# Conv statistics of a two-branch encoder: channel blocks summed on VectorE, two matmuls instead of eight, behind another block

### What does this kernel compute?

```python
def layer(x, conv_hist, ...):
    h = x @ w_in
    u, v, ga, bv, bg, gb = split(h, 6 blocks of 512 columns)
    u = gelu(u); v = layer_norm(gelu(v), a_ln_g, a_ln_b)
    y_a = u * spatial_gating(v, a_ws, a_bias) * silu(ga)      # 128-position chunks, 8 heads
    a = bv * sigmoid(bg)
    c, new_hist = depthwise_causal_conv(conv_hist, a, b_conv_w, b_conv_b)   # width 31
    y_b = silu(layer_norm(c, b_ln_g, b_ln_b)) * silu(gb)
    y = concat(y_a, y_b) @ w_out
    return layer_norm(ALPHA * x + y, post_ln_g, post_ln_b), new_hist, v
```

### Which lines change?

ScalarE no longer writes a bf16 copy of the conv output, and its squares are written as f32. VectorE gets a new function, run behind the post norm of the unit before, that adds up the four channel blocks of the conv output and of the squares in f32 and writes the two sums as bf16. Each statistic is then one matmul on a sum instead of four on the blocks. On TensorE and on ScalarE, and in the ring of banks, the statistics of a prompt unit stand behind u instead of in front of it. On VectorE the shift of v's norm comes ahead of the rsqrt. The scratch tiles of the rsqrt and of the gating result move into the f32 tile of the squares.

```diff
@@ ring of banks @@
         for j in range(un.nj):
             pb.add((n, "v", j), "A")
+        for m in range(4):
+            pb.add((n, "u", m), "A")
         if n:
             pb.add((n, "mean", 0), "A")
             pb.add((n, "sq", 0), "D")
-        for m in range(4):
-            pb.add((n, "u", m), "A")
@@ tiles @@
-        cbf = sb("cbf", [128, 4, TT], BF16)
-        csq = sb("csq", [128, 4, TT], BF16)
+        csq = sb("csq", [128, 4, TT])
-        half = lambda t, h: t[:, 2 * h:2 * h + 2, :].rearrange("p m t -> p (m t)").bitcast(F32)
-        tmpd = [half(cbf, 0), half(cbf, 1), half(csq, 0), half(csq, 1)]
+        tmpd = [csq[:, m, :] for m in range(4)]
+        csum = csq[:, 1, :].bitcast(BF16).rearrange("p (b t) -> p b t", t=TT)
@@ TensorE @@
         def pe_stats(e, un):
-            for kind, src in [("mean", cbf), ("sq", csq)]:
+            for b, kind in enumerate(["mean", "sq"]):
                 key = (un.n, kind, 0)
                 pe_free(e, key)
-                e.wait_ge(s_ev["A"], pb.empty((un.n, "conv", 3)))
-                for m in range(4):
-                    ins = e.matmul(bank(key)[:, 0:un.T], lhsT=onesb[:], rhs=src[:, m, 0:un.T], start=(m == 0), stop=(m == 3))
-                ins.then_inc(s_grp, 1)
+                e.wait_ge(s_cadd, 6 * un.n + 5 + b)
+                e.matmul(bank(key)[:, 0:un.T], lhsT=onesb[:], rhs=csum[:, b, 0:un.T], start=True, stop=True).then_inc(s_grp, 1)
                     pe_v(e, un)
+                    pe_in_block(e, un, "u")
                     pe_stats(e, un)
-                    pe_in_block(e, un, "u")
                     pe_in_block(e, un, "ga")
@@ ScalarE @@
-                e.activation(out=csq[:, m, 0:T], in_=bank(key)[:, 0:T], func=AF.Square, bias=cbc(l, m), scale=1.0)
-                e.activation(out=cbf[:, m, 0:T], in_=bank(key)[:, 0:T], func=AF.Identity, bias=cbc(l, m),
+                e.activation(out=csq[:, m, 0:T], in_=bank(key)[:, 0:T], func=AF.Square, bias=cbc(l, m),
                              scale=1.0).then_inc(s_ev["A"], 1)
                 act_v(e, un)
+                act_u(e, un)
                 act_mean(e, un)
-                act_u(e, un)
                 act_vn(e, un)
@@ VectorE @@
+        def dve_csum(e, un):
+            n, T = un.n, un.T
+            c = lambda m: cT[:, m, 0:T]
+            q = lambda m: csq[:, m, 0:T]
+            acc = rstd_b[:, 0:T]
+            a0 = 6 * n
+            e.wait_ge(s_ev["A"], pb.empty((n, "conv", 1)))
+            e.tensor_tensor(out=acc, in0=c(0), in1=c(1), op=ALU.add).then_inc(s_cadd, 1)
+            e.tensor_tensor(out=q(0), in0=q(0), in1=q(1), op=ALU.add).then_inc(s_cadd, 1)
+            e.wait_ge(s_ev["A"], pb.empty((n, "conv", 2)))
+            e.wait_ge(s_cadd, a0 + 2)
+            e.tensor_tensor(out=acc, in0=acc, in1=c(2), op=ALU.add).then_inc(s_cadd, 1)
+            e.tensor_tensor(out=q(0), in0=q(0), in1=q(2), op=ALU.add).then_inc(s_cadd, 1)
+            e.wait_ge(s_ev["A"], pb.empty((n, "conv", 3)))
+            e.wait_ge(s_cadd, a0 + 4)
+            e.tensor_tensor(out=csum[:, 0, 0:T], in0=acc, in1=c(3), op=ALU.add).then_inc(s_cadd, 1)
+            e.tensor_tensor(out=csum[:, 1, 0:T], in0=q(0), in1=q(3), op=ALU.add).then_inc(s_cadd, 1)
                 if n:
                     dve_out(e, units[n - 1])
+                    dve_csum(e, un)
                     dve_vbn(e, un)
+                    dve_vshift(e, un)
                     dve_rstd(e, un)
-                    dve_vshift(e, un)
```

More of the change, by code:

```diff
@@ L216, in build_nc @@
         s_rs = sem("rs")
+        s_cadd = sem("cadd")
         s_cn = sem("cn")
@@ L269, in build_nc @@
         avb_f = [cT[:, l, :] for l in range(DEPTH)]
-        vbb = [csq[:, l, :] for l in range(DEPTH)]
+        vbb = [csq[:, l, 0:256].bitcast(BF16) for l in range(DEPTH)]
         junk = nt_a[:].bitcast(BF16).rearrange("p (b t) -> p b t", t=TT)
-        half = lambda t, h: t[:, 2 * h:2 * h + 2, :].rearrange("p m t -> p (m t)").bitcast(F32)
-        tmpd = [half(cbf, 0), half(cbf, 1), half(csq, 0), half(csq, 1)]
+        tmpd = [csq[:, m, :] for m in range(4)]
+        csum = csq[:, 1, :].bitcast(BF16).rearrange("p (b t) -> p b t", t=TT)
         ostage, avg_s, avb_s = tTt[0:NS, 0, :], tTt[0:NS, 1, :], tTt[0:NS, 2, :]
```

### What does the profiler show before the change?

The page is one execution under the profiler, slowest core; times in us unless marked ns, Lnnn a source line. Parts: engine busy times, 40 slices in busy tenths (PEclk is TensorE's granted clock), DMA queues, the critical chain, the costliest instruction groups (busy, mean ns, idle before and its releaser), DMA issues.

```text
span 2238.6 us, 42471 instructions; the slowest of 8 cores (2225.9 to 2238.6 us)
## 1 busy us (share of the span) xinstructions
PE 2125.1 (95%) x14062; PEld 984.5 (44%) x14256; DVE 1393.0 (62%) x2167; ACT 1093.4 (49%) x2007; POOL 873.4 (39%) x1269
## 2 busy tenths in 40 slices
PE   5799999999889999999999999999989999999995
PEld 2344444444434444444444444444444444444442
DVE  2366666676556666667576667666674666676666
ACT  1454545555445454555444455544454544555453
POOL 0234433443423444345344334424440443343344
PEclk9899999999999999999999999999999999999998
DMA  9766565455636645546997443544235434434331
GB/s 159 163 153 139 114 131 133 118 133 138 116 88 153 152 105 130 134 124 143 190 182 173 116 121 102 133 116 134 72 110 120 116 99 116 120 108 135 116 95 60
DMA packets 207366, 283.07 MB, mean 126 GB/s; under 512 B 94192, under 2 KB 160112, under 8 KB 203056
## 3 DMA queue, kind: packets, MB, share of 16 engines
q1 hardware_dynamic: 191920, 229.24, 39.1%
q0 software_dynamic: 15232, 51.12, 13.7%
HBM read 140.20 MB, written 85.54 MB: 101 GB/s over the span
## 4 chain that ended last, share of the span: by engine, by line
PE 90%; DMA 3%; issue 2%; DVE 2%; SPq 1%; ACT 1%; POOL 1%; POOLq 0%; DVEq 0%; ACTq 0%
PE pb L323 47%; PE pb L416 18%; PE pb L356 10%; PE pb L335 10%; PE pb L366 3%; DMA w_v<-wb 2%; SPq L958 1%; PE pb L400 1%; DMA Sb<-a2T 1%; DVE xres L642 0%; POOL psc L827 0%; POOL yT L867 0%; ACT nt_a L470 0%; DVE yT L636 0%; DVE xres L656 0%
## 5 line engine op out<-in xcount | busy, mean ns | idle before, releaser
L416 PE MATMUL pb<-w_o,yT 128*128 128x512 bf16 (+1 forms) x2046 | 458.2, 382 | 15.1 <-POOL yT L867 10.2
L656 DVE SCALAR_TENSOR_TENSOR xres<-xres,pb 128x512 f32<-128x512 f32 (+1 forms) x260 | 173.2, 684 | 351.5 <-PE pb L416 351.5
L470 ACT ACTIVATE nt_a<-xres 128x512 bf16<-128x512 f32 (+1 forms) x260 | 162.7, 626 | 364.6 <-DVE xres L656 364.6
L416 PEld LDWEIGHTS pb<-w_o,yT 128*128 128x128 bf16 x2080 | 205.0, 99 | 262.4 <-issue 22.0
L825 POOL TENSOR_TENSOR psc<-pst 128x2 f32<-128x2 f32 x130 | 86.8, 668 | 565.1 <-ACT nt_a L470 565.0
L860 POOL TENSOR_TENSOR tT<-tT,tmpa 128x512 f32<-128x512 f32 x128 | 171.4, 1367 | 328.1 <-ACT tmpa L555 328.1
L323 PE MATMUL pb<-xT,w_bg 128*128 128x512 bf16 (+1 forms) x1057 | 233.1, 375 | 21.7 <-DMA w_bg<-wb 19.7
L491 ACT ACTIVATE sgb<-pb 128x512 f32<-128x512 f32 x128 | 76.4, 597 | 360.0 <-PE pb L323 360.0
L356 PE MATMUL pb<-Sb,Wst 128*32 128x512 bf16 (+1 forms) x4352 | 235.6, 375 | 16.9 <-DMA Sb<-a2T 16.1
L642 DVE SCALAR_TENSOR_TENSOR xres<-xres,psc,pg 128x1024 f32<-128x1024 f32 x130 | 167.5, 1288 | 121.3 <-POOL prs L838 119.2
L323 PE MATMUL pb<-xT,w_bv 128*128 128x512 bf16 (+1 forms) x1084 | 230.6, 370 | 6.5 <-DVE cbf L746 5.5
(11 more groups left out here) (99 smaller groups left out, 2668.3 us busy)
## 6 DMA issues: line engine op xcount, KB each, us to landing
Sb<-a2T SPq DMA_DIRECT2D x512, 135.0 KB, 3.7
xres<-xp SPq DMA_DIRECT2D x64, 512.0 KB, 9.2
x1f<-xres SPq DMA_DIRECT2D x64, 512.0 KB, 2.8
xres<-x1f SPq DMA_DIRECT2D x64, 512.0 KB, 6.4
yp<-xres SPq DMA_DIRECT2D x64, 512.0 KB, 3.0
xT<-xpT POOLq DMA_DIRECT2D x16, 1024.0 KB, 10.0
x1b<-xres POOLq DMA_DIRECT2D x64, 256.0 KB, 4.7
w_o<-wb POOLq DMA_DIRECT2D x4, 1024.0 KB, 23.5
```

The costliest lines, as they stand in the source:

```text
L416: ins = e.matmul(bank(key)[:un.pt, :], lhsT=yT[:, k, 128 * j:128 * j + un.pt], rhs=W["o0" if n2 == 0 else "o1"][:, k, :], start=(k == 0), ...
L470: e.activation(out=junk[:PT, n2, :], in_=xres[j][:PT, 512 * n2:512 * n2 + 512], func=AF.Square, accum_out=pst[:PT, j, 1, n2:n2 + 1]).then_ ...
L656: e.scalar_tensor_tensor(out=xres[j][:PT, 512 * n2:512 * n2 + 512], in0=xres[j][:PT, 512 * n2:512 * n2 + 512], scalar=ALPHA, in1=bank(key) ...
```

### How fast was the old version?

| | before |
|---|---|
| time, median of 3 runs | 2243.17 us |
| the profiled execution's own time | 2240.27 us |
| span of its slowest core (all: 2225.9 to 2238.6) | 2238.6 us |
| mean granted TensorE clock of that core | 0.982 |
| TensorE matmul busy | 2125.1 us, 95% |
| VectorE busy | 1393.0 us, 62% |
| ScalarE busy | 1093.4 us, 49% |
| GpSimd busy | 873.4 us, 39% |
| chain that ended last, share on TensorE | 90% |

### What did the forecast say?

TensorE was taken to set the period, about 65.2 us per prompt unit. Saving 43 us alone gave 2200 us; net +2.2 us in 31 units gave 2312, and with a slower clock possible 2322 was taken, range 2235 to 2372.

### Faster or slower?

New time over old: 1.0648, so slower.

The changed kernel takes 2395.8 us (median of five runs) against 2243.17. The ratio is 1.0648, 95% interval 1.0585 to 1.0712: slower by 6.5%. The profiled execution has a span of 2392.1 us on its slowest core, 153.5 us more than before.

What follows compares the result with a forecast made beforehand.

Steps and rivals of the forecast that it cites:

- What the six saved matmuls are worth: Statistics on TensorE: two matmuls instead of eight save 1.29 us per unit, about 43 us over 33 units.
- The meeting on SBUF and the wait it makes: Late rsqrt and normalisation on VectorE meet GpSimd's u-times-gate products: about 4 us added, bv waits about 3.5 us per unit.
- The clock: On TensorE, bv behind a wait may run slower, 8.85 us instead of 7.07; some units might pay these 1.8 us.
- ScalarE's saved evictions and VectorE's added sums: Six additions of about 0.69 us fall where VectorE is idle or early; ScalarE's four saved evictions are off the path.
- The prediction's own case in which all units pay for the clock: Units pay 1.8 us more for bv at a slower clock: 2330 to 2366 us, said of some units.

### Why was the prediction right in its cause and too small in its size?

The main cause of the 153 us: the statistics were put behind the block u, which puts VectorE's rsqrt and normalisation about 6.5 us later in a unit (22.9 us behind the start of conv instead of 16.4), under the products of u and its gate on GpSimd. The two engines hold each other up there (VectorE takes 1.57 us instead of 0.69 for an operation, GpSimd 1.71 instead of 1.27 for a product), the gating eviction that frees the PSUM banks for the next unit's bv comes 3.46 us too late in nearly every unit (122.8 us of waiting in 31 units, two of them the sample units), and bv then runs 1.3 to 3.0 us longer at a lower clock. With the order alone changed, and no sums, the kernel took 2362.7 and 2399.57 us; with the sums alone, and the old order, it was no different from before (ratio 1.0021, 0.9964 to 1.0077).

- **What the six saved matmuls are worth: right.** They were taken as 1.29 us per unit. With GpSimd's products held back until the normalisation was done, a unit of the second layer took 64.04 us instead of 65.23, 1.19 less. This is the gain that the change had to give, and lost.
- **The meeting on SBUF and the wait it makes: right.** The prediction took four VectorE operations to meet four GpSimd products, about 4 us in all, and a wait of 3.5 us in front of bv; the trace has four at 1.57 us instead of 0.69, 3.5 us in all, and a wait of 3.46 us. That the wait came out so well is partly luck: the prediction's terms add up to a normalisation that ends at 1879.1 us in the time of the old trace, and it went on with 1878.5; this slip and a price that was too high (1.75 us for an operation that meets a product) cancel. With GpSimd's products held back, the chain from the first rsqrt step to the gating eviction went from 16.1 back to 12.6 us, and the wait was gone. The Trainium skill's page "SBUF — State Buffer", section "Who interferes with whom", says that a VectorE instruction with two SBUF inputs contends with a GpSimd instruction that reads SBUF, that the port pair they share is an exclusive lock, and that a VectorE instruction with at most one SBUF input, outside the 2-port modes, does not contend; by this the gating eviction, which reads one of its two tensors from PSUM, stays free. The rows agree: with GpSimd at work beside them, in the run that held its products back, four gating evictions took 2.72 us, 0.68 each.
- **The clock: the step that failed.** The prediction knew that the one such wait in the old trace was followed by a bv of 8.85 instead of 7.07 us, a slower clock, and charged it to some of the units only, without a reason for which: 10 of the 79 us that it added. The trace has it in every unit: in the 29 prompt units in which TensorE waited in front of bv, bv took 8.39 to 10.03 us, 2.15 more than 7.07 in the mean, 62 us in all. The granted clock was 0.80 in the bv of the unit read. That this is the clock and not late banks is shown by the run in which TensorE repeated matmuls through the wait: bv took 7.07 us, the clock of the unit was 1.00, and the kernel took 2338.09 and 2362.32 us with more work in it.
- **The sample units and the end: left out.** The two units of 64 positions wait 9.4 us each in front of bv, 18.9 us against 0.9 before. Their statistics stand behind VectorE's post norm and sums now; with those of the first unit, which hardly changed, they wait 27.1 us against 15.7. The last output projection waits 17.7 us against 13.4 for all such waits before. Together that is some 34 us, which the prediction doesn't name.
- **The sum again, from the two traces:** the waits in front of bv grew by 116.4 us (122.8 against 6.4), those of the statistics by 11.4 and of the last projection by 4.3, and bv's lower clock by 60 (62 less the 2 us of the one slow bv before). The saved matmuls gave 33 times 1.29, 43 us, back. That makes 149 of the 153.5 us. The prediction's own case in which all units pay for the clock was 2366 us, near the top of its range: what it gave as the far end was the rule, and the sample units came on top.
- **ScalarE's saved evictions and VectorE's added sums: right that they don't make the time here.** ScalarE fell from 1093.4 to 1019.6 us and VectorE rose from 1393.0 to 1571.2. With the old order the time was that of before; only there the sums were late for their matmuls, by about 0.6 us a unit, half of the gain.

One thing stays open. Holding GpSimd's products back gave the gain in the second layer and not in the first, where conv waited 2.6 to 4.9 us in eleven units for its shifted copies. The load that GpSimd issues beside them there is the likely cause, since two units without a load so close behind the copies didn't wait, but moving it by itself was not tried.

### What carries over to other kernels?

When a block is moved behind another on the engine that sets the time, follow what it feeds through the other engines, until the instruction that frees a buffer for the busy engine; here the delay of 6.5 us by itself just fitted (with GpSimd's products held back, bv waited 0.3 us at most in all but one of the prompt units), and the 3.5 us by which the two engines held each other up became the wait, against a gain of 1.3 us. When VectorE's or GpSimd's work is moved in time, look whether the two meet, and price it from a place in the trace where they already do. And when a forecast puts the same wait into every unit, look in the old trace at how fast TensorE ran behind such a wait, and make the case in which every unit pays for it part of the middle of the range and not its end. Here 3.46 us were paid for every time, and 2.60 us in five of 24 units.

### What was not expected of the hardware?

A wait in every unit that is 0.9 us longer went with a much larger loss behind it. Behind waits of about 2.60 us (the order alone changed) 19 of 24 bv blocks took 7.07 us and five 8.5 to 8.8; behind 3.46 us or more (the full change) all 29 took 8.39 us or more. So the kernel with six more matmuls per unit was quicker in one of its two runs by some 30 us (2362.7 against 2393.3 at the least; its other run took 2399.57), and the one that computed a block three times over was quicker in both (2338.09 and 2362.32). The length of the wait doesn't decide alone: with GpSimd's products held back, conv took 8.75 and 8.78 us instead of 7.09 behind waits of 2.76 and 2.68 us in the first layer. What else decides was not tried.
